# Hybrid decoder trunk on one Trainium2 core: packed strips with short picks, pairs grouped by shape, a bank for the third value turn, head statistics and root broadcasts handed over head by head

## The chip, the core and the metric

The kernel runs on one core of one Trainium2 chip. The metric is the time of one execution on the device in microseconds (us); lower is better. The core has five engines that work side by side and wait for each other through semaphores: TensorE (PE, with its weight loads PEld), VectorE (DVE), ScalarE (ACT), GpSimd (POOL) and SyncE (SP), which here only issues DMAs. ACT issues DMAs too. PE writes to PSUM, which has eight banks of 512 fp32 columns.

## What is computed

Two layers of a decoder trunk act on 256 prompt rows and 8x8 sample rows (together T=320 columns of the transposed activations). A layer has a half-step SwiGLU FFN, a token mixing stage, and another FFN, each between RMS norms. The mixing stage has 8 HGRN2 heads and 16 Mamba-2 heads, whose outputs are concatenated in front of one output projection:

```python
u = xn @ w_in
q, fr, iv, go, z, xbc, dt = jnp.split(u, PROJ_SPLITS, axis=-1)
# HGRN2: S_t = diag(exp g_t) S_{t-1} + k_t^T v_t ; o_t = S_t^T q_t
A = jnp.einsum('bhtk,bhsk,bhtsk->bhts', qc, kc, decay)       # lower triangle
o_intra = jnp.einsum('bhts,bhsv->bhtv', A, vc)
o_hg = _rmsnorm(o_hg, hg_norm_w) * jax.nn.silu(go)           # by head
# Mamba-2: h_t = exp(dt_t a) h_{t-1} + dt_t x_t B_t^T ; y_t = h_t C_t
scores = jnp.einsum('bthn,bshn->btsh', cc, bc) * Lm
y_intra = jnp.einsum('btsh,bshp->bthp', scores, xc * dtc[..., None])
o = jnp.concatenate([o_hg, y], axis=-1) @ w_out
```

The states of the 8 sample sequences come from HBM and go back to it, for each head.

## The kernel before, in words

*Dense products.* All weights are fp32 and are split in two fp32r parts: ACT copies RAW to WH (`split_hi`, L683), DVE subtracts to WL (`split_lo`, L1078), and `dense` (L1592) multiplies three times: WH by the high part of the activations, WH by the low, WL by the high. A weight unit holds 2048 columns; two slots of RAW, WH and WL alternate. A unit of 256 output columns takes 48 matmuls, a half unit (`half_unit`, L1631) 24. Every engine has its own program in a fixed order; `beside(place)` puts the half units of the next projections into the gaps of the mixing stage (PE fills banks 6 and 7, and ACT empties both after the second half).

*HGRN2, `hgrn(l, g)`, two groups of four heads.* The decayed triangle A is computed by a tree of block sizes 1 to 64. At each level DVE forms W from K, Q and the running products SUF and PRE (L1340 to L1345). PE multiplies W by itself in strips of 32 rows (`scores`, L1704; `STRIPS` names the strips), the two prompt tiles and the sample tile into three banks, b to b+2 with b=3*(i%2). DVE picks from the banks what belongs to the level by a mask (`pick`, L1279: COPY_PREDICATED into APR, 128x512 for each prompt tile, and into ASM, 64x256, for levels 0 to 3). PE's scores of level i wait for DVE's W of that level and for pick i-2. The value turns (VF to VTOK, L1718) use banks 4, 5 and again 4, so that the third stands behind ACT's copy of the first. After the tree W[:,1] is formed (L1355), and PE turns the keys (kturn, banks 0 to 2). Then for each head PE multiplies values by APR, S1 by W, and 64 rows of values by ASM (L1825 to L1828), the blocked queries by the sample states (L1834), and updates the states (L1845). The tail: sums of squares of the four heads (L1856), then half unit 13; root on ACT; broadcast of the roots by SEL (L1865) in two pairs into banks 4 and 5, each pair followed on DVE by one GO product of 640 columns (L1386), with half units 14 and 15 behind the pairs in the first group and none in the second.

*Mamba, `mamba(l)`, eight pairs of heads.* For pair i PE turns the eight sample states (L1958), forms their update (L1966), the prompt state products (L1974 to L1976), the running sums of the next pair (L1897, from 16 rows), the CM strips (L1985, 128x32), the inner product of DTX by ST and STS (L1994, 128x64 and 64x64 tiles), and adds the state part back (L1998, L2001), which waits for ACT's YX copies. POOL decays the states, DVE adds the update (ssm_new), SP stores the states and then fetches those of pair i+3 into the same slot of three (L488 to L499), in the order of its queue. POOL's CM copies, WX products and DVE's `weigh` stand ahead of the pairs.

## Time and profile before

| | |
|---|---|
| median of 3 runs | 1773.55 us (1773.19 to 1773.87) |
| the profiled execution | 1774.21 us, its span 1772.4 us |
| PE busy | 1721.6 us, 97%, 13858 matmuls |
| DVE busy | 1025.3 us, 58% |
| ACT busy | 781.9 us, 44% |
| POOL busy | 264.3 us, 15% |
| dense matmuls (L1595 to L1597) | 9582 |
| state fetch, 512 KB, median from issue to landing | 4.2 us |

Read it so: PE's busy share is high, so time can be won only where PE waits or where its own instructions take less. An fp32 matmul shows as two records. A row of the timeline merges equal instructions that follow each other; its first number is the start, the second the time until the last one's end, and the bracket gives the idle time before it and what ended it. Because matmuls overlap, the distance between the starts of two rows tells what a group cost, not its length.

### The profile page before, as it was taken

What the parts mean: (1) busy time and instruction counts of PE and PEld (TensorE: products, weight loads), DVE (VectorE), ACT (ScalarE), POOL (GpSimd) and SP (SyncE); (2) the same over time, 40 slices, a digit from 0 to 9 for tenths busy, and PEclk for the clock granted to TensorE, in tenths of its full rate; (3) what the DMA queues carried; (4) which work ended last, traced back from release to release, by engine and by line L of the source; (5) the groups of instructions that cost most, each with busy time, mean ns of one, the idle gap of its engine ahead of it and who ended that gap; (6) DMA issues with size and microseconds to landing.
All of it is one profiled execution on the core that took longest, in us unless ns stands there. A gap on an engine that the chain in (4) does not pass through costs nothing. (4 is left out here: it accounts for less than half of the span.)

```text
span 1772.4 us, 32082 instructions
## 1 busy us (share of the span) xinstructions
PE 1721.6 (97%) x13858; PEld 1631.5 (92%) x13858; DVE 1025.3 (58%) x1234; ACT 781.9 (44%) x936; POOL 264.3 (15%) x151
## 2 busy tenths in 40 slices
PE   8999999999999999999999999999989999999998
PEld 7999999988886999999999999998887869999998
DVE  5454346868688655453364453669596874644533
ACT  5444245433275454442354432543324653644423
POOL 0112000031315002110011110000404240011100
PEclk9999999999999999999999999999999999999999
DMA  5544443544444434444434444344535363345442
GB/s 157 161 144 142 157 130 119 156 149 132 141 148 135 150 116 146 148 157 144 154 109 158 148 142 152 113 143 140 154 120 172 113 189 121 118 142 161 146 143 77
DMA packets 237495, 250.32 MB, mean 141 GB/s; under 512 B 6936, under 2 KB 221664, under 8 KB 237398
## 3 DMA queue, kind: packets, MB, share of 16 engines
q1 hardware_dynamic: 199280, 230.18, 40.8%
q10 hardware_dynamic: 38118, 18.72, 3.8%
q8 instruction: 76, 1.25, 0.3%
q14 instruction: 21, 0.17, 0.0%
HBM read 228.36 MB, written 20.52 MB: 140 GB/s over the span
## 5 line engine op out<-in xcount | busy, mean ns | idle before, releaser
L1082 DVE TENSOR_TENSOR WL<-RAW,WH 128x2048 fp32r<-128x2048 f32 x200 | 466.8, 2334 | 413.7 <-ACT WH L681 413.3
L1595 PE MATMUL PS<-XH,WH 128*128 128x320 f32 x2140 | 677.8, 317 | 5.3 <-ACT KF L816 2.3
L1597 PE MATMUL PS<-XH,WL 128*128 128x320 f32 x2140 | 663.1, 310 | 0.0
L1596 PE MATMUL PS<-XL,WH 128*128 128x320 f32 x2140 | 662.9, 310 | 0.0
L681 ACT ACTIVATE WH<-RAW 128x2048 fp32r<-128x2048 f32 x200 | 382.5, 1913 | 522.1 <-PE PS L1597 521.9
L1595 PEld LDWEIGHTS PS<-XH,WH 128*128 128x128 f32 x2140 | 403.3, 188 | 30.9 <-issue 16.5
L1596 PEld LDWEIGHTS PS<-XL,WH 128*128 128x128 f32 x2140 | 403.6, 189 | 2.0 <-issue 0.2
L1597 PEld LDWEIGHTS PS<-XH,WL 128*128 128x128 f32 x2140 | 403.4, 189 | 0.0
L1595 PE MATMUL PS<-HH,WH 128*128 (+1 forms) x1054 | 329.2, 312 | 1.6 <-DVE XC L1494 1.4
L1597 PE MATMUL PS<-HH,WL 128*128 (+1 forms) x1054 | 325.7, 309 | 0.0
L1596 PE MATMUL PS<-HL,WH 128*128 (+1 forms) x1054 | 325.7, 309 | 0.0
L661 POOL TENSOR_TENSOR SR<-SG,RINV 128x640 f32<-128x640 f32 x44 | 105.9, 2407 | 759.3 <-ACT SG L767 715.3
L1595 PEld LDWEIGHTS PS<-HH,WH 128*128 128x128 f32 x1054 | 197.9, 188 | 5.0 <-DVE HL L1200 2.3
L1596 PEld LDWEIGHTS PS<-HL,WH 128*128 128x128 f32 x1054 | 197.9, 188 | 0.7
L1597 PEld LDWEIGHTS PS<-HH,WL 128*128 128x128 f32 x1054 | 197.8, 188 | 0.0
L1244 DVE TENSOR_TENSOR SG<-PS,RINV 128x640 f32<-128x640 f32 x44 | 36.3, 824 | 97.2 <-PE PS L1597 77.8
L1249 DVE TENSOR_TENSOR HF<-SR,PS 128x640 f32<-128x640 f32 x44 | 36.1, 821 | 96.0 <-PE PS L1597 64.8
L681 ACT ACT_TABLE_LOAD x20 | 25.7, 1283 | 74.3 <-PE PS L1597 74.3
L681 ACT ACTIVATE XB<-PS 128x512 f32<-128x512 f32 (+2 forms) x30 | 10.4, 408 | 86.4 <-PE PS L1597 86.4
L587 POOL TENSOR_TENSOR VM<-VTOK,BLK 64x512 f32<-64x512 f32 x16 | 28.0, 1749 | 136.1 <-ACT VTOK L681 136.1
L649 POOL TENSOR_TENSOR SIN<-SIN,DEC 128x1024 f32<-128x1024 f32 x16 | 39.7, 2480 | 42.1 <-PE PS L1958 42.1
L1283 DVE COPY_PREDICATED APR<-MASK,PS 128x512 f32<-128x512 uint8 x64 | 43.3, 730 | 0.0
(303 smaller groups left out, 1557.5 us busy)
## 6 DMA issues: line engine op xcount, KB each, us to landing
RAW<-w_in SPq DMA_DIRECT2D x52, 1024.0 KB, 5.2
RAW<-ffn_w_gate SPq DMA_DIRECT2D x44, 1024.0 KB, 5.3
RAW<-ffn_w_up SPq DMA_DIRECT2D x44, 1024.0 KB, 5.3
RAW<-ffn_w_down SPq DMA_DIRECT2D x44, 1024.0 KB, 4.9
RAW<-w_out SPq DMA_DIRECT2D x16, 1024.0 KB, 4.9
SIN<-state_ssm SPq DMA_DIRECT2D x16, 512.0 KB, 4.2
ssm_sample<-SIN SPq DMA_DIRECT2D x16, 512.0 KB, 4.8
SIN<-state_hgrn ACTq DMA_DIRECT2D x12, 512.0 KB, 4.3
```

The costliest lines, as they stand in the source:

```text
L587: nc.gpsimd.tensor_tensor(VM[:], *blocked(VTOK[0:NS, 2, h * KD:(h + 1) * KD], KD), ALU.mult).then_inc(vm_ready.sem, 1)
L649: nc.gpsimd.tensor_tensor(s[:], s[:], DEC[:, i % 2].rearrange("p (b o) -> p b o", o=1).broadcast_to([P, NB, P]), ALU.mult).then_inc(sdecay ...
L661: nc.gpsimd.tensor_tensor(SR[:, par], SG[:, par], RINV[:].rearrange("p (o t) -> p o t", o=1).broadcast_to([P, 2, T]), ALU.mult).then_inc(s ...
L681: return nc.scalar.activation(out, in_, ACT.Copy, scale=scale)
L1082: V.tensor_tensor(WL[:, slot, :], RAW[:, slot, :], WH[:, slot, :].bitcast(F32), ALU.subtract).then_inc(lo_ready.sem, 1)
L1244: V.tensor_tensor(SG[:, par], PS[:, 4 * par:4 * par + 2, 0:T], RINV[:].rearrange("p (o t) -> p o t", o=1).broadcast_to([P, 2, T]), ALU.mul ...
L1249: V.tensor_tensor(HF[:, par], SR[:, par], PS[:, 4 * par + 2:4 * par + 4, 0:T], ALU.mult).then_inc(h_ready.sem, 1)
L1283: q = V.copy_predicated(APR[:, n], MASK[:, i:i + 1, :].broadcast_to([P, HG, P]), PS[:, b + n, :].rearrange("p (h t) -> p h t", t=P))
L1595: pe.matmul(out, wh, hi, start=first, stop=False)
L1596: pe.matmul(out, wh, lo, start=False, stop=False)
L1597: return pe.matmul(out, wl, hi, start=False, stop=last_)
```

## The change

- Scores: the strips of all tiles of a level are written packed, 32 columns each (64 at the last level), into one bank. DVE picks levels 0 to 5 from it into a compact APC (256 and 128 columns) with a compact mask. ACT (`tops`) places APC's strips in APR and ASM, six copies, and copies the strips of the last two levels from PSUM itself, three copies. The picks of the last two levels leave DVE.
- The third value turn goes to bank 2; its wait and that of the level-1 scores are dropped. The key turns wait for ACT's copies instead.
- ASM, STS, and the rows above 64 of VTOK and DTX are zeroed by POOL, so that the sample products use all 128 rows.
- Tail: half of unit 13 goes ahead of the head statistics; roots are broadcast and multiplied head by head.
- Pairs: the product back of pair i moves behind the state turns of pair i+1; the state products go ahead of the update; the inner product is done in four strips of 32.
- Start: a compact mask is formed by four copies; two row loads share a semaphore.

```diff
-STRIPS = (*(tuple((j, 32 * j, 32) for j in range(4)) for _ in range(6)), ((0, 32, 32), (2, 96, 32)), ((0, 64, 64), (1, 64, 64)))
+STRIPS = (*(tuple((j, 32 * j) for j in range(4)) for _ in range(6)), ((0, 32), (2, 96)), ((0, 64), (1, 64)))
+TREE_END = 6
@@ POOL, hgrn
             nc.gpsimd.memset(ASM[:], 0.0).then_inc(hgz_ready.sem, 1)
+            nc.gpsimd.memset(APC[:], 0.0).then_inc(hgz_ready.sem, 1)
+            pool.wait_ge(hgz_ready.sem, hgz_ready.after(l, g * 5 + 4))
+            nc.gpsimd.memset(VTOK[NS:P, 2, :], 0.0).then_inc(hgz_ready.sem, 1)
...
@@ POOL, mamba, ahead of WX
+            pool.wait_ge(csturn_ready.sem, csturn_ready.after(l, 1))
+            pool.wait_ge(cm_ready.sem, cm_ready.after(l, 3))
+            nc.gpsimd.memset(DTX[NS:P, 2, :], 0.0).then_inc(cm_ready.sem, 1)
...
+            nc.gpsimd.memset(STS[NS:P], 0.0).then_inc(cm_ready.sem, 1)
@@ ACT, hgrn, called at i == 7
+        def tops(l, g):
+
+            act.wait_ge(picked.sem, picked.after(l, (g + 1) * TREE_END))
+            for j in range(4):
+                p = slice(32 * j, 32 * j + 32)
+                copy(APR[p, :, :, p]..., APC[p, 0:2]...).then_inc(apr_ready.sem, 1)
+            for j in range(2):
+                p = slice(32 * j, 32 * j + 32)
+                copy(ASM[p, :, p], APC[p, 2]).then_inc(apr_ready.sem, 1)
+            act.wait_ge(score_ready.sem, score_ready.after(l, g * 8 + 7))
+            for j in (0, 2):
+                ...
+            act.wait_ge(score_ready.sem, score_ready.after(l, g * 8 + 8))
+            copy(APR[0:64, :, :, 64:P]..., PS[0:64, 3, :]...).then_inc(apr_ready.sem, 1)
@@ DVE, constants
+        for j in range(4):
+            p = slice(32 * j, 32 * j + 32)
+            V.tensor_copy(MASKC[p], MASK[p, 0:TREE_END, p])
@@ DVE, pick
-            for n in range(2):
-                q = V.copy_predicated(APR[:, n], MASK[:, i:i + 1, :].broadcast_to([P, HG, P]), ...)
+            q = V.copy_predicated(APC[:, 0:2]..., MASKC[:, i:i + 1, :].broadcast_to([P, 2 * HG, 32]),
+                                  PS[:, b, 0:2 * HG * 32]...)
             if i < 4:
-                q = V.copy_predicated(ASM[:], MASK[0:NS, i:i + 1, 0:NS].broadcast_to([NS, HG, NS]), ...)
+                q = V.copy_predicated(APC[0:NS, 2], MASKC[0:NS, i:i + 1, :].broadcast_to([NS, HG, 32]), ...)
@@ DVE, hgrn
+                V.tensor_tensor(p2, p2, last(p1, m), ALU.mult).then_inc(tree_ready.sem, 1)
                 dve.wait_ge(score_ready.sem, score_ready.after(l, g * 8 + i))
-                V.tensor_tensor(p2, p2, last(p1, m), ALU.mult).then_inc(tree_ready.sem, 1)
-                pick(l, g, i - 1)
+                if i <= TREE_END:
+                    pick(l, g, i - 1)
...
-            pick(l, g, 7)
...
-            for j in range(2):
-                dve.wait_ge(obc_ready.sem, obc_ready.after(l, g * 2 + j + 1))
-                h = slice(2 * j, 2 * j + 2)
-                V.tensor_tensor(GO[:, h], GO[:, h], PS[:, 4:6, 0:T], ALU.mult).then_inc(gor_ready.sem, 1)
+            for h in range(HG):
+                dve.wait_ge(obc_ready.sem, obc_ready.after(l, g * 4 + h + 1))
+                V.tensor_tensor(GO[:, h], GO[:, h], PS[:, 4 + h % 2, 0:T], ALU.mult).then_inc(gor_ready.sem, 1)
@@ DVE, spans
-                dve.wait_ge(y_ready.sem, y_ready.after(l, i - 1))
+                dve.wait_ge(st_used.sem, st_used.after(l, i - 1))
@@ PE, hgrn
-            pe.wait_ge(vtok_ready.sem, vtok_ready.after(l, g * 3 + 1))
-            turn(PROJ[g][3][:], TURNS[2], 4, vturn_ready)
+            turn(PROJ[g][3][:], TURNS[2], 2, vturn_ready)
...
+            pe.wait_ge(apr_ready.sem, apr_ready.after(l, g * 9 + 8))
+            pe.wait_ge(vtok_ready.sem, vtok_ready.after(l, g * 3 + 3))
             for j, n in enumerate(TURNS):
                 turn(W[:, 1], n, j, kturn_ready)
             beside(8)
-            pe.wait_ge(picked.sem, picked.after(l, g * 8 + 8))
+            pe.wait_ge(apr_ready.sem, apr_ready.after(l, g * 9 + 9))
...
+            half_unit(l, unit(U_IN + 14 + 8 * g), 7, 1, range(0, 4))
             pe.wait_ge(sqo_ready.sem, sqo_ready.after(l, g * 4 + 4))
...
-            beside(13)
+            half_unit(l, unit(U_IN + 14 + 8 * g), 7, 1, range(4, 8))
...
+            for h in range(HG):
+                if h > 1:
+                    pe.wait_ge(gor_ready.sem, gor_ready.after(l, g * 4 + h - 1))
+                pe.matmul(PS[:, 4 + h % 2, 0:T], SEL[:, h], RTO[:], start=True, stop=True).then_inc(obc_ready.sem, 1)
+                if h % 2:
+                    beside(14 + h // 2)
@@ PE, mamba
-            pe.wait_ge(gor_ready.sem, gor_ready.after(l, 4))
-            by_columns(l, unit(U_IN + 23), (4, 5))
+            for s in range(2):
+                pe.wait_ge(gor_ready.sem, gor_ready.after(l, 7 + s))
+                half_unit(l, unit(U_IN + 23), 4 + s, s)
@@ PE, pairs, behind the state turns
+                if i:
+                    weighted_back(i - 1)
+                    pe.wait_ge(spn_ready.sem, spn_ready.after(l, i))
...
                 for n, (t0, tn) in enumerate(TILES):
+                    for j in range(4):
+                        c = 2 * i * HD + 32 * j
+                        q = pe.matmul(PS[32 * j:32 * j + 32, 0, t0:t0 + tn], DTX[:, n, c:c + 32],
+                                      ST[:, i % 2, n, j // 2] if n < 2 else STS[:, i % 2, j // 2], ...)
+                q.then_inc(st_used.sem, 1)
+            weighted_back(PAIRS - 1)
```

## Rows read from the trace of the kernel before

**Rows 1.** PE's timeline, first head group of layer 0. Columns: start, length, instruction, count, idle before.

```profile
326.72 0.99 PE L1711 MATMUL PS<-QF,KF 128*32 128x32 f32 x80
...
329.14 0.66 PE L1718 MATMUL PS<-IDENT,VF 128*128 128x128 f32 x4 [1.43 <-ACT VTOK L681]
...
333.24 0.99 PE L1711 MATMUL PS<-W 128*32 128x32 f32 x80
...
337.87 0.99 PE L1711 MATMUL PS<-W 128*32 128x32 f32 x80
...
368.36 1.53 PE L1718 MATMUL PS<-IDENT,W 128*128 128x128 f32 x12 [1.74 <-DVE W L1355]
```

**Rows 2.** The same view, second head group.

```profile
419.41 0.66 PE L1718 MATMUL PS<-IDENT,VF 128*128 128x128 f32 x4 [1.76 <-ACT VTOK L681]
...
423.57 0.99 PE L1711 MATMUL PS<-W 128*32 128x32 f32 x80
...
439.39 0.76 PE L1711 MATMUL PS<-W 128*32 128x32 f32 x64 [1.85 <-DVE W L1341]
...
449.43 0.70 PE L1711 MATMUL PS<-W 128*32 128x32 f32 x32 [1.17 <-DVE W L1341]
...
460.76 1.54 PE L1718 MATMUL PS<-IDENT,W 128*128 128x128 f32 x12 [1.95 <-DVE W L1355]
```

**Rows 3.** DVE's timeline, picks of a level.

```profile
332.62 1.36 DVE L1283 COPY_PREDICATED APR<-MASK,PS 128x512 f32<-128x512 uint8 x2
333.87 0.42 DVE L1286 COPY_PREDICATED ASM<-MASK,PS 64x256 f32<-64x256 uint8 x1
334.19 0.81 DVE L1340 TENSOR_TENSOR W<-KF,SUF 128x640 f32<-128x640 f32 x1
```

**Rows 4.** Timeline of PE and DVE, tails of the first and second group.

```profile
402.22 0.74 PE L1856 MATMUL PS<-SQO,ONES 128*32 128x320 f32 x8 [0.62 <-DVE SIN L1374]
...
501.87 0.81 DVE L1386 TENSOR_TENSOR GO<-GO,PS 128x640 f32<-128x640 f32 x1
...
504.99 0.42 PE L1595 MATMUL PS<-XH,WH 128*128 128x320 f32 x1 [0.91 <-DVE GO L1386]
```

**Rows 5.** PE's timeline, pair 3 of layer 0, to the start of pair 4.

```profile
555.87 1.04 PE L1958 MATMUL PS<-IDENT,SIN 128*128 128x128 f32 x8
...
558.23 0.39 PE L1975 MATMUL PS<-BTOK,WX 128*128 128x128 f32 x2
558.45 0.39 PE L1976 MATMUL PS<-HT,XC 128*128 128x128 f32 x2
558.77 0.81 PE L1897 MATMUL PS<-CUMT,IDENT 16*128 16x320 f32 x4
559.50 0.65 PE L1985 MATMUL PS<-HTS,CM 128*32 128x128 f32 x16
560.08 0.66 PE L1994 MATMUL PS<-ST,DTX 128*64 128x128 f32 x8
...
561.47 0.39 PE L1958 MATMUL PS<-IDENT,SIN 128*128 128x128 f32 x2
```

**Rows 6.** ACT's timeline at the first scores.

```profile
327.85 0.69 ACT L824 ACTIVATE GO<-PS 128x640 f32<-128x640 f32 x1
```

**Rows 7.** POOL's timeline ahead of the pairs.

```profile
530.80 1.91 POOL L632 TENSOR_TENSOR WX<-DTX,REM 128x1024 f32<-128x1024 f32 x1 [3.06 <-DVE DTX L1458]
```

**Rows 8.** Timelines of SP's queue and of PE, last pairs.

```profile
569.82 0.43 SPq L499 DMA_DIRECT2D ssm_sample<-SIN  x1
574.55 0.38 SPq L490 DMA_DIRECT2D SIN<-state_ssm  x1
...
578.67 0.50 PE L1958 MATMUL PS<-IDENT,SIN 128*128 128x128 f32 x3
```

**Rows 9.** Engines by stretch. Columns: us, busy by engine, granted clock, DMA share, GB/s.

```profile
462.20:465.60 3.40, 3.40 (x15) 3.40 (x15) 0.00 (x0) 1.05 (x3) 0.18 (x2) 0.51 0.59 176
```

**Rows 10.** PE's timeline at the start.

```profile
7.06 1.33 PE L1579 MATMUL PS<-IDENT,XROW 128*128 128x128 f32 x5 [1.33 <-DVE BLK L1127]
```

More of the change, by code:

```diff
@@ L193, in build @@
     FB, e = place("FB", [NS, 2, NB], F32, e)
+    MASK, e = place("MASK", [P, 8, P], U8, e)
     MS, e = place("MS", [P, DT_, T], F32, arena)
@@ L236, in build @@
     S2, e1 = place("S2", [P, HG, KD], F32, e1)
+    APC, e1 = place("APC", [P, 3, HG, 32], F32, e1)
     assert e0 <= at_hl and e1 <= at_hl + FT * T * 4
@@ L305, in build @@
     params_done = sig("params_done")
-    x_rows_in = tuple(sig(f"x_rows_in{n}") for n in range(3))
+    x_rows_in = tuple(sig(f"x_rows_in{n}") for n in range(2))
     bank_free = sig("bank_free", 6)
@@ L843, in values @@
                 act.wait_ge(vturn_ready.sem, vturn_ready.after(l, g * 3 + j + 1))
-                copy(VTOK[0:tn, n, :], PS[0:tn, 4 + j % 2, :]).then_inc(vtok_ready.sem, 1)
+                copy(VTOK[0:tn, n, :], PS[0:tn, (4, 5, 2)[j], :]).then_inc(vtok_ready.sem, 1)
         def newest_tap(l, q):
@@ L1629, in by_arrival, with half_unit @@
             q.then_inc(stat_ready.sem, 1)
-        def half_unit(l, u, bank, s):
+        def half_unit(l, u, bank, s, part=range(DT_)):
             slot, n, _ = u
             pe.wait_ge(lo_ready.sem, lo_ready.after(l, n) + 1)
-            for k in range(DT_):
+            for k in part:
                 q = dense(PS[:, bank, 0:T], slot, k * 256 + s * P, XH[:, k], XL[:, k], k == 0, k == DT_ - 1)
-            if s:
+            if s and part[-1] == DT_ - 1:
                 q.then_inc(unit_done.sem, 1)
@@ L1790, in hgrn @@
                 pe.wait_ge(w_ready.sem, w_ready.after(l, g * 16 + 2 * i))
-                if i == 1:
-                    pe.wait_ge(vtok_ready.sem, vtok_ready.after(l, g * 3 + 3))
-                else:
-                    pe.wait_ge(picked.sem, picked.after(l, g * 8 + i - 1))
+                if i > 1:
+                    pe.wait_ge(picked.sem, picked.after(l, g * TREE_END + i - 1))
                 if g == 1 and i == 7:
@@ L1827, in hgrn @@
                 pe.matmul(PS[:, h, P:SEQ], S1[:, h], W[:, 0, h, P:SEQ], start=False, stop=True, skip_group_check=True)
-                pe.matmul(PS[:, h, SEQ:T], VTOK[0:NS, 2, c], ASM[:, h], start=False, stop=False, skip_group_check=True)
+                if h == 0:
+                    pe.wait_ge(hgz_ready.sem, hgz_ready.after(l, g * 5 + 5))
+                pe.matmul(PS[:, h, SEQ:T], VTOK[:, 2, c], ASM[:, h], start=False, stop=False, skip_group_check=True)
                 if h == 0:
@@ L1948, in mamba, with weighted_back @@
             pe.wait_ge(dtx_ready.sem, dtx_ready.after(l, 3))
+            def weighted_back(i):
+                pe.wait_ge(yx_ready.sem, yx_ready.after(l, 4 * i + 4))
+                pe.matmul(PS[:, 0, P:SEQ], YX[:, 0].rearrange("p h d -> p (h d)"), IDENT[:], start=False, stop=True,
+                          skip_group_check=True)
+                pe.matmul(PS[:, 0, SEQ:T].rearrange("p (j c) -> p j c", c=2 * SL), YX[:, 1].rearrange("p h d -> p (h d)"),
+                          IDENT[:].rearrange("p (j c) -> p j c", c=32)[:, :, 0:2 * SL], start=False, stop=True,
+                          skip_group_check=True).then_inc(y_ready.sem, 1)
             for i in range(PAIRS):
@@ L1959, in mamba @@
                 q.then_inc(hts_turned.sem, 1)
+                if i:
+                    weighted_back(i - 1)
+                    pe.wait_ge(spn_ready.sem, spn_ready.after(l, i))
+                else:
+                    pe.wait_ge(ht1_ready.sem, ht1_ready.after(l, 1))
+                    pe.wait_ge(wx_ready.sem, wx_ready.after(l, 4))
+                pe.matmul(PS[:, 1, 2 * P:3 * P], WXB[:, cc], BTOK[:, 0, g * P:(g + 1) * P], start=True, stop=False)
+                pe.matmul(PS[:, 1, 2 * P:3 * P], WX[:, 1, cc], BTOK[:, 1, g * P:(g + 1) * P], start=False, stop=True)
+                pe.matmul(PS[:, 1, 0:P], XC[:, 10 + g, P:SEQ], HT1[:, cc], start=True, stop=True)
                 pe.wait_ge(bmk_ready.sem, bmk_ready.after(l, g + 1))
```

92 lines of the change are left out of this document (41 added, 51 removed).

## The prediction

> **What bounds the kernel now.** I read the profile's page first: TensorE (PE) is busy 97% of the span, so a microsecond counts only if PE waits in it, or if an instruction of PE itself gets shorter. About 80% of PE's matmuls are dense weight products whose number and shape stay the same. I therefore laid the PE timeline of the mixing stage side by side with DVE's and ACT's and looked for two things: bracketed idle times, and start-to-start distances longer than the work.
>
> First head group: PE waits 1.43 us for the copied value turn after the first scores, and 1.74 us before the key turns for DVE's last product [rows 1]. Between, a level takes 4.63 us (333.24 to 337.87), scores plus one dense half unit. Second head group: PE waits 1.76 us for the values, and three times for DVE's products, 1.85, 1.17 and 1.95 us [rows 2]. There DVE is the bound: in a level it spends 1.25 us on two wide picks (332.62 to 333.87) and 0.32 us on the sample pick (to 334.19) beside four products of 0.8 us that overlap a little [rows 3], together about PE's 4.63 us; it also splits the next weights in every other level, and for that PE then waits. Behind the trees PE waits 0.62 us for the head statistics, and in the second group 0.91 us for the last root product [rows 4]. In the pairs of the Mamba part PE hardly waits, yet pays about 0.1 us whenever the shape of its tile changes: 0.22 us from one 128x128 product to the next, 0.32 us to one of another shape [rows 5].
>
> **Part by part, for one layer** (the second shows the same waits; I double at the end).
>
> *Tree, first group.* The third value turn goes to a bank of its own, so the 1.43 us go. Next PE needs bank 6, which ACT empties with its SiLU until 328.54 [rows 6]; without the wait PE would be there at 326.72+0.92+0.41=328.05. Dense work starts at about 328.6 instead of 329.55: 0.95 us. The stalls for ACT's projections in the levels stay. At the end DVE has shed picks: a pick is now 256 columns for the prompt and 128 for the sample. From 1.25 us for 2x512 columns and 0.32 for 256, I take 0.33 and 0.18, so 0.51 instead of 1.57 us (1.06 less) in levels with a sample part, 0.33 instead of 1.25 in two others, and the last two picks leave DVE. That is 4x1.06+2x0.92+1.25 = 7.3 us before the last product, more than the wait of 1.8 us. Gain 0.95+1.8=2.8 us. The nine small ACT copies that place the strips (about 0.3 us each by width, 2.7 us) lie in ACT's gaps between projections (it is busy 44% of the span); only the last depends on the last scores, and PE has 3.7 us of dense work before it needs it. If that cover were gone, they would cost up to 2.7 us a group.
>
> *Tree, second group.* The wait for the values gives nothing by itself: the next scores start at 423.57 [rows 2], when DVE's first weighted pair is ready. DVE gets there about 1.1 us sooner, from the tail of the first group (0.75 us, below) and a last root product half as wide (0.37 us). PE waits 1.5 us there instead. From those scores to the key turns it took 460.76-423.57=37.2 us, with DVE never idle and PE idle for 1.85+1.17+1.95=5.0 us. DVE, less 7.3 us of picks, needs 29.9 us; PE, less its waits, 32.2 us, and I add 0.4 us in which ACT empties bank 6 behind the shorter scores. So 32.6 us, PE the bound: gain 4.6 us, plus the 1.1.
>
> *Tails.* Twelve dense matmuls (1.8 us) in front of the statistics cover the 0.62 us and cost one change of shape; with the cheaper hand-over from the product before, 0.75 us, counted above for the first group. The roots are ready 1.2 us after the statistics, and 1.8 us of dense work lie between. In the second group the tail hangs on DVE, whose convolution taps end at 501.87 [rows 4], so the 0.75 us is lost. Then: product of head 0 until 502.3, broadcast 2 until 503.2, product until 503.65, dense work from 503.7 instead of 504.99. Gain 1.3 us.
>
> *Head products.* The 64-row sample product becomes a 128-row one. One change of shape less in each of 8 heads, by [rows 5] 0.1 us and some of its own start: I take 0.15, 1.2 us in all (ends 0.8 and 1.6). Zeroed rows come from POOL: four more clears a layer, each 1 us or less, all waiting ahead of work that has time. The two in Mamba fall in the 3.06 us for which POOL idles before WX [rows 7].
>
> *Pairs.* A pair now takes 5.60 us (555.87 to 561.47) [rows 5]. With the inner product as 4 strips of 32 rows, shape by shape, I get: state transposes 0.88, products back 0.44, state products 0.77, sample update 1.06, running sums 0.74, CM strips 0.46, inner product 0.74: 5.1 us. Doubling the number of instructions of the inner product is cheap by the trace: the CM strips, 16 passes of them, take 0.58 us (559.50 to 560.08) [rows 5], four running at a time. The Trainium skill (TensorEngine Tiling (Array Packing), Instruction Overhead) speaks against it: each matmul has about 60 cycles of overhead. By it the twelve added passes would cost an estimated 0.3 us a pair, and most of the 0.5 us would be gone.
> But these 0.5 us are not PE's to keep. A pair's state goes back to HBM, and only then may the state three pairs on be fetched into its slot; both are in SP's queue in order. The store issued at 569.82 lets the fetch go at 574.55, 4.7 us later, and PE begins the last pair with that state at 578.67, another 4.1 us later, which is about what such a fetch takes (4.2 us, median of the profile) [rows 8]. Store, fetch issue and the next two issues make about 5.9 us a pair in SP's queue, above PE's 5.1 and above its 5.6 of today. So from the fifth pair on PE waits for states. The first pair also loses some 0.7 us, because the state products now stand before the sample update and POOL's last WX is not ready. The last pair ends 0.4 us later, since the product back waits for ACT behind everything else. Net I take -0.2 us a layer (ends -1 and +3).
> The Trainium skill (DMA: Bandwidth & Descriptors, Anatomy of one DMA) gives 2.0 us plus bytes/436 GB/s, an estimated 3.2 us for 512 KB. By it the loop would be shorter than a pair and the pairs would gain some 3 us a layer; the trace's 4.7 us decides.
>
> *Clock.* In each layer one stretch of 3.4 us runs at half the granted clock, 1.2 instead of 2.4 GHz, costing some 1.5 us. The one of the first layer follows the 1.95 us wait [rows 2, 9], that of the second layer a run of small products. The first cause goes, the second may hit anywhere: I credit 1.5 us for both layers together (ends 0 and 3; if PE's new waits for states bring more, -3).
>
> *Start.* Four copies for the compact mask stand before the constant that PE waits for at 7.06 [rows 10]: 4x0.17=0.7 us later. Folding the third row-load semaphore costs nothing: PE takes the second tile almost 2 us later.
>
> **Sum.** 2.8+1.1+4.6+1.3+1.2-0.2=10.8 us a layer, 21.6 for two; +1.5-0.7 gives 22.4 us. The profiled execution took 1774.21 us (span 1772.4), 0.66 above the median of 1773.55. 1774.2-22.4=1751.8; against the median 1751.1. I say **1751 us**.
>
> **Rivals.**
> 1. *The states keep up* (shorter DMAs once PE is faster). For: no wait of PE for a state is in the rows of before, and how long a store takes may depend on what runs beside it. Against: 4.7 and 4.1 us leave the last fetch no slack at all [rows 8]. Time: 1751-6.4=1744.6. Chance 0.12. This is also where the Trainium skill's DMA page, cited above, points.
> 2. *The picks don't get cheaper by their width*, because 32-column runs carry a cost each. For: no row shows such a shape. Against: 256 columns already cost 0.32 us against 0.63 for 512 (half of 1.25) [rows 3]. DVE then keeps waits as now in the second group, less the last two picks; 2.5 us a layer less: 1756. Chance 0.08.
> 3. *More stretches at half clock*, from the new waits of 1 to 2 us for states. Each 1.5 us [rows 9]; two in place of the one credited: 1755. Chance 0.10.
> 4. *Slower*: the placing copies on ACT hold up the key turns. PE's wait for the strips stands before the key turns in each of four groups, with everything dense queued behind. Their slack is about 3.3 us; to turn 22.4 us into a loss they would have to be 5.6 us later than that in each group, so 0.3 us a copy must become about 1.3 us. With 1.5 us a copy: 1780. ACT takes 0.69 us for 640 columns, more than twice the width of most of these copies [rows 6]. Chance 0.01.
> 5. *The reorder does nothing*, DVE staying on the path for a reason I missed: 1770. Chance 0.02.
>
> **How the numbers follow.** My case has 0.67; its own range, from the ends above, is 1747 to 1755. Two in ten outside: I stretch it to rival 1 and rival 2, 1744 to 1757. A measurement of this kernel can tell about 0.2% (3.5 us) from no change; all cases but 4 and a remainder lie beyond: faster 0.98, same 0.01, slower 0.01.
>
> **What would show it.** Right: no VTOK wait on PE's first-level turn; copy-predicated forms of 128x256 at about 0.42 us and none on APR; the waits of rows 2 reduced to one of about 1.5 us at the first weighted scores; key turns of the second group about 4.6 us nearer to those scores; dense work within 1.9 us of the end of DVE's taps; PE idle before the state transposes of pairs 5 to 7, ended by a DMA; and pairs as a stage as long as before. Wrong: pairs 5.1 us apart to the end (rival 1), picks of 0.6 us or more (rival 2), or PE waiting on ACT's APR copies (rival 4).

## The result, and where the time went

The changed kernel takes 1758.26 us (median of four runs, 1756.65 to 1761.56), beside 1773.71 us (1773.19 to 1774.66) of the kernel before: ratio 0.9913, 95% interval 0.9898 to 0.9928. It gained 15.4 us where 22.7 were forecast, and ended 1.3 us above the range of 1744 to 1757. The profiled execution is the slowest of the four, 1761.56 us with a span of 1759.7, so its ledger below holds some 3 us more than the median. The page, of which the first and third line stand here:

```profile
span 1759.7 us, 32468 instructions
...
PE 1715.4 (97%) x14050; PEld 1636.3 (93%) x14050; DVE 997.8 (57%) x1206; ACT 795.9 (45%) x972; POOL 265.9 (15%) x163
```

Busy shares tell little here: PE is at 97% in both kernels. The useful view is PE's timeline of both kernels, cut where the same instruction begins. "The clock" in it is a stretch at 1.2 GHz that one of the two executions has there and the other has not. Differences are after minus before, in us, from the profiled executions; "forecast" is the prediction's, its head products at half for each group.

```
stretch (first instruction to first instruction)      layer 0   layer 1   forecast a layer
start, to the WDT turn of layer 0                       +2.08        -       +0.7 (once)
first group: first scores to key turns                  -2.73     -2.84     -2.8
first group: key turns to weighted scores of group 2    -0.56     -0.57     -1.7
second group: weighted scores to key turns              -4.71     -3.01     -4.6
second group: key turns to the AT products              -3.55     -2.03     -1.9 (and the clock, 1.53, in layer 0)
AT products to the first state turns                    +1.84     +0.28      0   (the clock, 1.5, in layer 1 of before)
pairs, first state turns to the statistics              +0.49     +2.99     +0.2
behind them                                             -0.34      0.00      0
sum                                                    -12.66 (1772.36 to 1759.70)
```

**What came as forecast: the trees.** PE's timeline in layer 0 (columns as in [rows 1]) and DVE's groups by line, over the first tree:

```profile
363.07 1.09 PE L1747 MATMUL PS<-W 128*32 128x64 f32 x32
...
422.36 0.99 PE L1747 MATMUL PS<-W 128*32 128x32 f32 x80 [1.47 <-DVE W L1357]
...
454.84 0.49 PE L1754 MATMUL PS<-IDENT,W 128*128 128x128 f32 x3
```

```profile
L1320 DVE COPY_PREDICATED APC<-MASKC,PS 128x256 f32<-128x256 uint8 x6 | 2.6, 440 | 0.0
L1323 DVE COPY_PREDICATED APC<-MASKC,PS 64x128 f32<-64x128 uint8 x4 | 1.1, 286 | 0.0
```

The last scores have no wait, the three waits of [rows 2] have become one of 1.47 us (forecast 1.5), and 422.36 to 454.84 is 32.5 us (forecast 32.6). A pick takes 0.44 and 0.29 us start to end, and 0.33 and 0.20 us to the next start.

**What did not: four places.** (1) Behind the last head, PE still waits, ahead of the dense work that was to cover the wait. (2) In layer 1 it waits 1.61 us ahead of the turns of XC (in layer 0 a stretch at 1.2 GHz just before fills the same wait). PE, the first row from layer 0 and the second from layer 1, then ACT in layer 0:

```profile
400.74 0.41 PE L1630 MATMUL PS<-XH,WH 128*128 128x320 f32 x1 [0.62 <-DVE SIN L1410]
...
1385.20 0.44 PE L1954 MATMUL PS<-IDENT,XC 128*128 128x128 f32 x2 [1.61 <-ACT CO L696]
```

```profile
517.75 1.07 ACT L874 ACTIVATE XC<-ACC 128x1024 f32<-128x1024 f32 x1 [0.57 <-DVE ACC L1345]
518.71 0.41 ACT L875 ACTIVATE XC<-ACC 128x256 f32<-128x256 f32 x1
519.03 1.43 ACT L696 ACTIVATE CO<-PS 27x1536 f32<-27x1536 f32 x1
```

ACT empties the banks for the turns (CO) only behind its last SiLU, and that waits for DVE's last tap. The tap ended 12.3 us behind the first AT product before and ends 15.0 us behind it now: PE came forward by 9.5 us up to here, the last tap by only 6.8.

(3) In the second group of layer 1, in the midst of 80 score products:

```profile
1290.00 0.71 PE L1747 MATMUL PS<-W 128*32 128x32 f32 x59
1292.24 0.46 PE L1747 MATMUL PS<-W 128*32 128x32 f32 x20 [1.53 <-issue]
```

(4) In the pairs, a plain pair takes 4.86 us (forecast 5.1). PE in pair 1 of layer 0, to the start of pair 2:

```profile
536.22 1.09 PE L2005 MATMUL PS<-IDENT,SIN 128*128 128x128 f32 x8
...
540.42 0.62 PE L2044 MATMUL PS<-ST,DTX 128*32 128x128 f32 x16
540.86 0.29 PE L2044 MATMUL PS<-STS,DTX 128*32 128x64 f32 x8
541.08 1.09 PE L2005 MATMUL PS<-IDENT,SIN 128*128 128x128 f32 x8
```

But pair 4 takes 7.69 us. DVE, POOL and PE in it:

```profile
553.64 2.35 DVE L1511 TENSOR_TENSOR ST<-ST,GM 128x512 f32<-128x512 f32 x1
555.93 0.28 DVE L1514 TENSOR_TENSOR STS<-STS,GM 64x128 f32<-64x128 f32 x1
556.13 2.27 DVE L1117 TENSOR_TENSOR WL<-RAW,WH 128x2048 fp32r<-128x2048 f32 x1
558.33 0.53 DVE L1529 SCALAR_TENSOR_TENSOR XC<-XC,PAR,PS 128x320 f32<-128x320 f32 x1
```

```profile
553.52 1.94 POOL L664 TENSOR_TENSOR SIN<-SIN,DEC 128x1024 f32<-128x1024 f32 x1 [1.91 <-ACT DEC L1018]
```

```profile
559.01 0.32 PE L2044 MATMUL PS<-ST,DTX 128*32 128x128 f32 x4 [2.63 <-DVE XC L1529]
```

The products back of a pair now come in the next pair, so XC of pair 3, which waits for them, comes behind DVE's split of the weights, and PE waits for it. PE also waits 1.1 us for POOL's WX in pair 0 and 0.9 us for ACT's HTS in pair 2. The stretches by engine (columns as in [rows 9]), after:

```profile
530.50:584.40 53.90, 48.08 (x574) 38.14 (x573) 44.43 (x81) 31.66 (x82) 21.05 (x11) 0.97 0.54 157
1395.20:1451.50 56.30, 50.48 (x574) 40.38 (x573) 44.68 (x81) 31.66 (x82) 19.76 (x11) 0.91 0.50 151
```

and before:

```profile
538.20:591.50 53.30, 51.63 (x477) 36.29 (x476) 42.55 (x81) 31.63 (x82) 22.74 (x11) 1.00 0.55 159
1410.90:1464.10 53.20, 51.53 (x477) 36.18 (x476) 42.55 (x81) 31.62 (x82) 22.78 (x11) 1.00 0.54 159
```

PE works 48.1 us instead of 51.6 in layer 0 and idles 5.8. In layer 1 the granted clock is 0.91 of full (10.2 us of the stage run at 1.2 GHz), and PE's busy time is 2.4 us longer with it.

### The profile page after: what moved, and what is told of

It is laid out like the page before. It is cut to its first block, busy times and chain, and to the rows that moved or that the text cites. A ratio compares the mean times of both kernels' runs of the same rounds, so it can differ in the third digit from the quotient of the medians.

```text
span 1759.7 us, 32468 instructions
## 1 busy us (share of the span) xinstructions
PE 1715.4 (97%) x14050; PEld 1636.3 (93%) x14050; DVE 997.8 (57%) x1206; ACT 795.9 (45%) x972; POOL 265.9 (15%) x163
## 4 chain that ended last, share of the span: by engine, by line
PE 85%; DVE 7%; ACT 5%; issue 2%; POOL 0%; ACTq 0%; DVEq 0%
PE PS L1630 25%; PE PS L1632 25%; PE PS L1631 25%; ACT WH L696 1%; DVE ACC L1345 1%; DVE WL L1117 1%; PE PS L1882 1%; PE PS L1747 1%; PE PS L1663 1%; DVE MS L1257 1%; DVE X L1262 1%; PE PS L2022 1%; PE PS L2005 1%; PE PS L1871 1%; ACT ACC L869 0%
## 5 line engine op out<-in xcount | busy, mean ns | idle before, releaser
L664 POOL TENSOR_TENSOR SIN<-SIN,DEC 128x1024 f32<-128x1024 f32 x16 | 34.8, 2173 | 51.0 <-ACT DEC L1018 33.7
L582 POOL TENSOR_TENSOR SUF<-ONES 128x1280 f32<-128x1280 f32 x4 | 13.4, 3344 | 192.2 <-PE PS L1632 192.2
```

Of the source, the lines that this page charges most:

```text
L664: nc.gpsimd.tensor_tensor(s[:], s[:], DEC[:, i % 2].rearrange("p (b o) -> p b o", o=1).broadcast_to([P, NB, P]), ALU.mult).then_inc(sdecay ...
```

## The experiments

Each was timed beside the kernel before, whose median was 1773.6 to 1775.0 us from one timing to the next; so ratios are compared (interval in brackets), with after at 0.9913. Executions of one variant differ by 1 to 8 us, and most intervals overlap, so stages are read from the profiles, one execution for each kernel. Beside e9_pool_four, e10_best3 and e11_best4, two of the eleven executions of before took 1787 and 1790 us, which pulls these three ratios down and widens their intervals; by the medians they are 0.988, 0.988 and 0.987.

### The tail and the CO copy

e2_tail moves PE's first dense quarter; e5_co moves ACT's copy.

```
-            pe.wait_ge(snew_ready.sem, snew_ready.after(l, g * 4 + 4))
             half_unit(l, unit(U_IN + 14 + 8 * g), 7, 1, range(0, 4))
+            pe.wait_ge(snew_ready.sem, snew_ready.after(l, g * 4 + 4))
```

> After, with the first dense quarter of the tail moved ahead of the wait for VectorE's last state sum, in both groups of both layers. Theory: the 0.78 us that TensorE idles behind the last YT product is this wait and not the one for the squares, so 0.6 to 0.8 us a group come back, 2.4 to 3 us in all, the first group's surely, the second group's only where VectorE's taps don't end later. Rival (the time is waited behind the dense quarter all the same, since squares and taps follow the same sum on VectorE): below 0.5 us.

Measured: 1755.90 us, 0.9890 (0.9875 to 0.9905). From the third head to the statistics each of the four groups is 0.82 us shorter (13.75 us instead of 14.57). So the wait was the one for the state sum, as the theory says. But only in the first groups is the 0.82 us kept. In the second group PE then waits longer for one of DVE's products with the roots (layer 0, after and then e2_tail):

```profile
PE PS L1902 <- DVE GO L1421: 0.5, 1, 0.5
```

```profile
PE PS L1901 <- DVE GO L1421: 1.3, 1, 1.3
```

Key turns to AT products take 47.8 us as in after, and the stage behind is 0.3 us shorter (27.6 instead of 27.9). That makes 2.3 us in all; the medians differ by 2.4, and the intervals of the ratios overlap.

```
+            copy(CO[:]..., PS[0:27, 0:3, :]).then_inc(co_ready.sem, 1)
             act.wait_ge(xc_ready.sem, xc_ready.after(l, 4))
             conv_silu(l, 2)
-            copy(CO[:]..., PS[0:27, 0:3, :]).then_inc(co_ready.sem, 1)
```

> After, with ACT's copy CO (it empties banks 0 to 2) moved ahead of the last SiLU of the convolution, which waits for VectorE's taps. Theory (in the stage between the AT products and the first state transposes, TensorE now comes 1.8 us earlier and waits 1.6 us for CO, which stands on ACT behind the SiLU and so behind VectorE's last tap at 516.5; so the 1.8 us won in the tail are given back here): the wait goes, the stage from the AT products to the first state transposes is 26.1 us instead of 27.9 in both layers, 3 to 3.6 us in all. Rival (TensorE needs the last SiLU anyhow, for the transposes that follow): below 1 us in all. Rival (the lost time there is the half clock alone): no change.

Measured: 1756.85 us, 0.9900 (0.9885 to 0.9916). In layer 0 the stage from the AT products to the first state turns is 26.6 us instead of 27.9. What is left is a wait for the SiLU itself, in e5_co:

```profile
517.71 0.74 PE L1954 MATMUL PS<-IDENT,XC 128*128 128x128 f32 x5 [0.37 <-ACT XC L875]
```

In layer 1 a stretch at 1.2 GHz (CS turns 1.5 us later) hides the gain. So the theory holds with 1.3 us where it had 1.8, and the first rival is right for 0.5 us. With e2_tail's edit beside it (e10 below) the wait is gone: 26.04 us.

### The hole in the scores

e7_shift puts 34 products of 8 columns into PE's first wait; each shows as two records, as every fp32 matmul does.

```
+        for _ in range(34):
+            pe.matmul(PS[:, 5, 0:8], ONES[:], ONES[:, 0:8], start=True, stop=True)
```

> After, with 34 products of 8 columns put into TensorE's first wait, so that all its later instructions lie further on in its program; nothing else differs. Theory (the 1.7 us hole in the second head group of the second layer, which no semaphore explains, behind the 59th of 80 score records, is TensorE waiting for its own instructions: a 16 KB instruction transfer lands right then; it was behind the 37th where 22 records had been added ahead): the hole leaves this group of scores, shows up at the same count of records in the dense work before it or not at all, and 1 to 1.7 us come back, less up to 1 us at the start. Rival (it waits for data, or for a slot of VectorE): the hole stays behind the 59th record.

Measured: 1770.97 us, 0.9978 (0.9969 to 0.9988), some 12 us slower. PE's timeline at the start, and in the first group of layer 1, in e7_shift:

```profile
4.88 4.27 PE L1608 MATMUL PS<-ONES 128*128 128x8 f32 x20
...
1217.57 0.65 PE L1749 MATMUL PS<-W 128*32 128x32 f32 x51
1219.11 0.53 PE L1749 MATMUL PS<-W 128*32 128x32 f32 x29 [0.89 <-issue]
```

The price at the start was misjudged: 72 passes (68 new ones and 4 of after) take 0.21 us each, though they have 8 columns. PEld is busy for all of this time, so the loads of the 128x128 weights set it. The rows of x are turned at 20.1 us instead of 8.1. But the place moves: the group that had the hole takes 28.62 us from first weighted scores to the CROW turns instead of 30.32, a hole of 0.89 us stands a group earlier, and the second group of layer 0, 28.63 us in after, now takes 30.04. In e3_fill (below), where 22 records were added ahead of it, the same hole stands 22 records earlier, behind the 37th:

```profile
1291.49 0.53 PE L1747 MATMUL PS<-W 128*32 128x32 f32 x37
1293.71 0.65 PE L1747 MATMUL PS<-W 128*32 128x32 f32 x43 [1.70 <-issue]
```

So its place hangs on PE's own instruction count, not on data. In the twelve other variants, which keep the count up to there (or have it changed by one), it stands behind the 58th or 59th record. That it is the loading of instructions is likely, not shown: the page has a queue for them,

```profile
q8 instruction: 78, 1.28, 0.3%
```

so 16 KB each, and one such transfer runs from 1289.70 to 1290.84 in after, just where PE takes 59 products in 0.7 us; but it ends 1.4 us before PE goes on. The hole can cost more than its length: in e2_tail and e3_fill a stretch at 1.2 GHz stands right behind it (at 1291.5 and 1294.4), and the group takes 35.8 and 35.9 us from weighted scores to key turns instead of 34.2.

### The pairs

**Which wait binds?** e1_split takes the splits out of the way (ACT's ahead of the pairs, DVE's in four pieces behind XC of pairs 0 to 3). e3_fill leaves the wait but works through it, with eleven idle products (22 records, `hold_clock`). e4_pairs_old keeps the strips and restores the order inside a pair.

```
-                if i == 3:
-                    split_lo(l, ahead(unit(U_IN + 25)))
...
+                if i < 4:
+                    split_part(l, ahead(unit(U_IN + 25)), i)
```

> After, with the split of the weights behind the pairs taken out of their way: ACT's upper half before the first pair, VectorE's lower half in four pieces behind the products XC of pairs 0 to 3. Theory (the whole split stands ahead of XC of pair 3, which TensorE now waits for, and the wait brings a stretch at 1.2 GHz): the waits of 2.9 us in pair 4 and 0.9 us in pair 2 go, and the half-clock stretches at 560 and 1424 with them; pairs 4.9 us apart, the stage 41 to 43 us instead of 46.7, the kernel 7 to 12 us faster than after. Rival (the loop store, then fetch, of the states in SyncE's queue binds, as the prediction had it): TensorE waits for states from the fifth pair on, the stage stays at 45 us or more, 0 to 4 us in all. Rival (VectorE has no room for the pieces beside POOL): 0.3 to 0.6 us more in each of four pairs, 4 to 6 us faster.

```
+                if i == 4:
+                    hold_clock(7, 11)
                 pe.wait_ge(st_ready.sem, st_ready.after(l, 2 * i + 2))
```

> After, with 11 idle products (IDENT times IDENT, about 2.4 us) put into TensorE's wait of 2.6 to 2.9 us in pair 4, so that the wait stays but TensorE works through it. Theory (the wait costs its own length and, through the half clock behind it, 1.6 to 3 us more): the wait's length stays, the half-clock stretches at 560 and 1424 go, 3 to 5 us faster. Rival (those stretches come for another reason or cost nothing): same time as after, within 1 us.

```
+                (sample update)
                 pe.matmul(PS[:, 1, 2 * P:3 * P], WXB[:, cc], ...)
...
                 q.then_inc(st_used.sem, 1)
+                weighted_back(i)
-            weighted_back(PAIRS - 1)
```

> After, with only the order inside a pair as before (turns, sample update, state products, sums, strips, inner product, products back in the same pair); the strips stay. Theory (the reorder gives some 0.25 us a pair, and loses it all by XC of pair 3 and by the first pair's wait): no wait of 2.9 us in pair 4, pairs about 5.1 us apart, the stage 43 to 45 us, the kernel 3 to 7 us faster than after. Rival (the reorder is what saves, the strips nothing): the stage 46 us or more, time as after or slower.

Measured: e1_split 1759.32 us, 0.9913 (0.9899 to 0.9926); e3_fill 1762.65, 0.9927 (0.9914 to 0.9941); e4_pairs_old 1760.85, 0.9920 (0.9907 to 0.9934). None of the three is faster than after, so in all three the theory falls as to the time. In e1_split the wait in pair 4 is gone, and the stage is 53.1 and 53.0 us (after: 53.8 and 56.3), not the 2.9 us a layer shorter that the wait had cost, since others step in (PE's waits, layer 0):

```profile
PE PS L2052 <- DVE XC L1535: 1.5, 1, 1.5
PE PS L2013 <- DMA SIN<-state_ssm: 1.1, 1, 1.1
PE PS L2021 <- POOL WX L647: 1.1, 1, 1.1
```

In e3_fill the stretches at 560 and 1424 are gone. In layer 1 none is left in the pairs and the stage is 2.2 us shorter than in after (54.1 us), so there they did cost time. But in layer 0 others stand at 533 and 577 and make it 3.4 us longer (57.2 us), and the one behind the hole costs 1.7 us. Pairs 5 and 6 take 5.49 us each, waiting for XC: DVE's ST product takes 2.36 us in each of pairs 4 to 7. In e4_pairs_old pairs take 5.82 us, one like the other, with a wait of 0.5 us for the products back in seven of them:

```profile
PE PS L1991 <- ACT YX L696: 3.4, 7, 0.5
```

So the rival holds: in the old order the strips save nothing (the stage takes 54.3 us in both layers, 53.3 before), and it is the reorder that frees this wait.

**The shared operands and the loop of the states.** e6_add puts DVE's state sum ahead of its spans; e8_pool holds POOL's decay back; e9_pool_four adds a fourth buffer for the states in XL's space (i % 4 for i % 3, and the fetch of state i + 4 behind the store of state i).

```
+                V.tensor_tensor(s, s, PS[:, 2:4, :], ALU.add).then_inc(ssm_new.sem, 1)
                 if i + 1 < PAIRS:
                     spans(l, i + 1)
-                V.tensor_tensor(s, s, PS[:, 2:4, :], ALU.add).then_inc(ssm_new.sem, 1)
```

> After, with VectorE's sum of the state, SIN, ahead of its spans of the next pair, not behind them. Theory A (a loop binds the pairs: transposes of a state, update, sum, store, fetch of the state three pairs on, some 17 us for three pairs or 5.7 us a pair, of which 2.2 us are VectorE's spans standing ahead of the sum): state landings come 2 us earlier, no wait for a state is left, pairs that took 5.5 us in other runs take 4.9; by itself 0 to 3 us faster, since the 2.9 us wait for XC in pair 4 stays. Theory B (the spans are the tighter chain): TensorE waits longer for ST in every pair, 3 us slower or more.

```
                 pool.wait_ge(e_ready.sem, e_ready.after(l, 4 * i + 4))
+                if i:
+                    pool.wait_ge(st_ready.sem, st_ready.after(l, 2 * i + 2))
```

> After, with POOL's decay of a state held back until VectorE's two products with GM of the same pair are through. Theory (the two engines exclude each other on operands in SBUF, whoever begins first: with POOL 0.1 us ahead VectorE's product takes 2.3 us, with VectorE ahead 0.7): all ST products take about 0.7 us and the STS ones 0.3, the wait in pair 4 shrinks from 2.9 to 1.2 us or so (the split of the weights is still ahead of XC), 1.5 to 2 us a layer, 3 to 4 us in all. Rival (the loop over the states' stores and fetches takes it back): no more than 1 us, with waits for a state or for ACT in the pairs that follow.

> e8_pool, and a fourth buffer for the sample states, in the space of XL, which is free in the pairs; a state is fetched four pairs ahead of its use instead of three. Theory (with VectorE's products no longer starved, the loop over three buffers, transposes to sum 7.6 us, store 4.8, fetch 4.3, some 17 us for three pairs, is what holds pairs 4 to 7: in the second layer of e8_pool TensorE waits 4.2 us for states): no wait for a state is left, the pairs of the second layer 2 to 4 us shorter than in e8_pool, the first layer's 0.5 to 2 us. Rival (the loop only takes over where another wait stands just behind it): waits for XC or ST in the same places, 1 us or less.

Measured: e6_add 1772.58 us, 0.9993 (0.9983 to 1.0002): theory B holds. In pair 4 PE's wait for XC is 3.1 us, the stage of the pairs takes 61.1 and 59.8 us, and nearly the whole gain of the change is gone. e8_pool 1757.44 us, 0.9904 (0.9888 to 0.9920). DVE and POOL in pair 4 of e8_pool:

```profile
553.20 0.68 DVE L1513 TENSOR_TENSOR ST<-ST,GM 128x512 f32<-128x512 f32 x1
553.80 0.28 DVE L1516 TENSOR_TENSOR STS<-STS,GM 64x128 f32<-64x128 f32 x1
554.01 2.28 DVE L1119 TENSOR_TENSOR WL<-RAW,WH 128x2048 fp32r<-128x2048 f32 x1
```

```profile
554.25 3.79 POOL L666 TENSOR_TENSOR SIN<-SIN,DEC 128x1024 f32<-128x1024 f32 x1 [2.27 <-DVE STS L1516]
```

The ST product takes 0.68 us ahead of POOL, where it took 2.35 us begun 0.12 us behind it; POOL now takes 3.79 us, begun 0.24 us behind DVE's split. In after itself POOL's product takes 1.9 us alone and 2.4 us begun behind an ST product of 0.68 us. The Trainium skill (SBUF — State Buffer, Who interferes with whom) says that a VectorE instruction with two inputs in SBUF and a GpSimd instruction that reads SBUF exclude each other, and that the one issued first keeps the other out for its whole length; these rows agree. But the kernel gains only 0.8 us by the medians: the rival holds. In layer 0 the stage is 53.9 us as in after, with two stretches at 1.2 GHz (533 and 557) instead of one; in layer 1 the time saved is taken by the states. PE's waits in the pairs of layer 1, e8_pool:

```profile
PE PS L2007 <- DMA SIN<-state_ssm: 4.2, 4, 1.7
PE PS L2015 <- POOL WX L647: 1.1, 1, 1.1
```

and e9_pool_four, 1753.55 us, 0.9865 (0.9828 to 0.9902), layer 1:

```profile
PE PS L1635 <- ACT SP L701: 2.1, 1, 2.1
PE PS L2018 <- POOL WX L650: 1.1, 1, 1.1
PE PS L2038 <- ACT HTS L701: 0.9, 1, 0.9
PE PS L2049 <- DVE XC L1534: 0.9, 1, 0.9
```

No wait for a state is left, and from first to last state turn layer 1 takes 37.0 us instead of 40.3, layer 0 36.9 instead of 40.5. (The whole stage gains 3.6 us in layer 0 and only 0.4 in layer 1, where the 2.1 us for ACT's SP and a stretch at 1.2 GHz, at 1434.8, stand behind the last pair.) So the loop of turns, update, sum, store and fetch is real.

It binds without e8_pool's edit too. Layer 1 of e2_tail, e5_co and e7_shift has after's code in the pairs, no starved ST product behind the first pair (one in e5_co, in pair 5), and no stretch at 1.2 GHz. There PE waits for states before four or five of the last five pairs, up to 3.9 us in all. PE's waits in layer 1 of e2_tail and of e5_co:

```profile
PE PS L2004 <- DMA SIN<-state_ssm: 3.1, 4, 0.9
```

```profile
PE PS L2005 <- DMA SIN<-state_ssm: 2.2, 4, 0.8
```

The stage takes 53.3, 52.7 and 53.4 us in the three, as long as before. Where DVE's ST product falls just behind POOL's, as in both layers of after, the wait for XC comes first, and no wait for a state is seen; so too in layer 0 of e2_tail and e5_co and in both layers of e3_fill.

### Together

e10_best3 joins e1, e2, e5 and e8, puts MASKC's copies behind the constant, and the sample update first in pair 0; e11_best4 adds the four buffers. e12_best takes e1's part out again. e13_best_act has of e1's part only ACT's split ahead of the pairs, and e14_best_behind has in addition DVE's whole split behind XC of pair 3.

> After, with e1_split, e2_tail, e5_co and e8_pool together, MASKC's four copies behind the constant that TensorE waits for, and the sample update first in pair 0. Theory: start 1.1 us, tail 0.8 a group, CO 1.2 to 1.8 a layer, first pair 0.9 a layer, no waits for XC or ST; the three state buffers bind the pairs at about 5.6 us each from the fifth on. 8 to 11 us faster than after, about 1749. Rival (each wait removed is one that another takes over): no faster than e2_tail, 1756.

> e10_best3 with the four state buffers. Theory: all pairs 4.9 us apart, stage of the pairs 41 to 43 us, 3 to 5 us a layer faster than e10_best3: about 1741 to 1744. Rival (the states don't bind): as e10_best3.

> e11_best4 with both splits of the weights where after has them (ACT's in pair 1, VectorE's whole in pair 3): in e10 and e11 the four pieces cost waits of 2.5 to 2.9 us for VectorE's sums. Theory (the pieces fill VectorE, which has about 0.6 us a pair to spare, so each piece delays a sum): the waits for SIN go, 0.9 us for HTS in pair 2 and 0.9 us for XC in pair 4 come back, 0.5 to 1.5 us a layer less than e11_best4: 1747 to 1749. Rival: same as e11.

> e12_best with ACT's split ahead of the first pair. Theory: the 0.9 us for HTS in pair 2 go, in both layers, 1 to 1.8 us in all, unless the wait in pair 4 grows by as much. Rival (ACT is as late for HT1, and the first pair pays): no gain.

> e13_best_act with VectorE's whole split behind XC of pair 3 and not ahead of it. Theory (any 2.3 us on VectorE cost TensorE what exceeds VectorE's spare time of some 0.6 us a pair, wherever they stand): the wait for XC of 0.9 us turns into waits for ST or SIN of 1 to 2 us, no faster than e13. Rival (the order alone was the fault of the 2.9 us): 0.9 us a layer faster.

```
kernel            median us   ratio    interval            pairs, layer 0 / 1 (us)
before              1773.7    1                            53.3 / 53.3
after               1758.26   0.9913   0.9898 to 0.9928    53.8 / 56.3
e10_best3           1752.99   0.9861   0.9824 to 0.9898    53.3 / 54.8
e11_best4           1750.81   0.9857   0.9823 to 0.9892    52.2 / 52.6
e12_best            1745.50   0.9846   0.9833 to 0.9860    49.9 / 49.9
e13_best_act        1744.50   0.9838   0.9825 to 0.9852    49.0 / 49.0
e14_best_behind     1747.22   0.9849   0.9835 to 0.9862    50.8 / 50.8
```

Theory and rival of e10_best3 both miss: by the medians it is 5 to 6 us faster than after, not 8 to 11 and not 2 (the ratio, pulled down as said above, would make it 9). Its pieces of the split cost PE 2.5 us of waits for DVE's sums in layer 0 and 2.8 in layer 1, and in layer 1 it waits 3.6 us for states. In e11_best4 no wait for a state is left and the stage is 1.0 and 2.2 us shorter, less than the theory had, since the waits for the sums stay. They go with the pieces: e12_best is 4 to 5 us faster than e11_best4, more than expected. In e13_best_act the 0.9 us for HTS are gone as expected, 0.9 us a layer in the profiles; the times of the two kernels can't be told apart. Only one wait near 1 us is left between its first and last state turn:

```profile
553.65 0.64 PE L2053 MATMUL PS<-ST,DTX 128*32 128x128 f32 x16 [0.86 <-DVE XC L1533]
```

and e14_best_behind, without it, loses 2.9 us in pairs 5 and 6:

```profile
PE PS L2016 <- DVE SIN L1527: 1.2, 1, 1.2
```

So DVE's split of 2.3 us is paid in both places, as the theory says, but not equally. In a plain pair of e13_best_act DVE is busy for 3.9 of 4.86 us. Ahead of XC the split costs 1.1 us (pair 4 takes 5.92), behind XC 2.9 us, though DVE idles for 2.4 us there (551 to 566 us), waiting for PE's running sums. So the load alone does not set the price; the place counts for 1.8 us a layer. e13_best_act has the lowest median of all kernels, 29 us ahead of before and 14 ahead of the change. Its pairs:

```profile
528.50:577.50 49.00, 46.56 (x574) 36.53 (x573) 40.83 (x81) 29.83 (x81) 20.00 (x11) 1.00 0.59 173
1385.50:1434.40 48.90, 46.46 (x573) 36.42 (x572) 40.79 (x81) 29.94 (x81) 19.96 (x11) 1.00 0.60 174
```

## Why the prediction was right and wrong

The forecast was 22.4 us against the profiled execution, whose time fell by 12.65. The 9.8 us between, by steps:

- *Trees: right.* 2.73 and 2.84 us against 2.8 for the first group, 4.71 against 4.6 for the second in layer 0. In layer 1 1.7 us of it went into the hole of (3), which the prediction had no term for.
- *Tail of the first group: wrong, 1.1 us a layer.* "Twelve dense matmuls in front of the statistics cover the 0.62 us". The twelve stand behind the wait for DVE's last state sum, and it is this sum that PE was late for. I read the wait as one for the statistics, and did not look which line in the code the new dense work follows. e2_tail gives 0.82 us of it back. The other 0.3 us stand behind the statistics: from there to the second pair of root broadcasts PE takes 7.54 us, where before's 8.89 less the twelve dense matmuls (1.8) would be 7.1. What holds it there stays open.
- *Tail of the second group: right in itself* (2.02 and 2.03 us with half of the head products, against 1.9), *but not kept.* The step that failed is adding a local gain to the sum, for both layers, without asking what comes next on the path; the sum has no term for the stage between the AT products and the state turns, which puts it at nothing. CO, behind a SiLU, behind DVE's taps, was as late as before, and took 1.8 us back in each layer (e5_co, e10_best3).
- *Head products: right.* 0.19 us a head (7.56 against 7.94 us from the first product of YT to the third head's state scores, which is two heads), forecast 0.15.
- *Pairs as a stage: as forecast where the clock is full.* Forecast +0.2 us; +0.49 in layer 0, +2.99 in layer 1. Nearly all of the 2.99 comes from stretches at 1.2 GHz: they add 3.4 us (pairs 0, 1, 4 and 5 against the same pairs at full clock), of which a wait for XC that is 0.6 us shorter in pair 6 takes some back. Where no stretch falls into the pairs, the same code takes 52.7 to 53.4 us (layer 1 of e2_tail, e5_co and e7_shift), before 53.3.
- *A pair's own work: better than forecast.* A plain pair is 4.86 us, not 5.1: the inner product takes 0.66 us (forecast 0.74; 0.85 before), although its passes doubled. The prediction read the Trainium skill (TensorEngine Tiling (Array Packing), Instruction Overhead: about 60 cycles a matmul) as a price that twelve more passes add, so that most of the gain would be gone; this did not come. The 24 passes take 27 ns each, close to an estimated 25 ns for the page's 60 cycles at 2.4 GHz, where the 12 of before took 71 ns each.
- *The loop of the states: right, but not alone.* The loop, on which I put the whole loss, did not bind in this profile, and PE's idle time before the turns of pairs 5 to 7 that should have shown it is missing. Three waits, on DVE, ACT and POOL, came first, and the prediction had only POOL's (0.7 us; it is 1.1). This is the step that failed here: I moved the products back without listing what DVE has queued between y_ready of one pair and the next: its split of the weights, and an ST product that takes 2.35 us beside POOL. The loop does bind in layer 1 of the three kernels named above and of e8_pool, so rival 1 was wrong. Store and fetch of a state take 4.3 and 4.2 us in the median from issue to landing in the pairs of e1_split (layer 0). The prediction's estimate of 3.2 us by the Trainium skill (DMA: Bandwidth & Descriptors, Anatomy of one DMA) did not hold; the fit there is for DMAs on GpSimd's path, and these are issued by SyncE.
- *Start: 2.1 us instead of 0.7 in this execution.* The row turns begin 1.09 us later (four copies and their start, not 0.68); most of the rest goes with a half-clock stretch that ends at 24.3 us instead of 21.8. In e1 to e4 the same stage was -0.1 to +0.7 us.
- *Clock: the two stretches of before did go (3.1 us, not the 1.5 credited), and others took their place.* By the granted clock, before had two of 3.4 us behind its start, after has three of 3.4 and one of 6.8 us. So rival 3 came true in its count, though not behind waits for states, and the first of the four (at 505.6) costs nothing, since the wait for CO behind it is shorter by as much. In every other kernel's profile they lie elsewhere; of the other executions only the mean granted clock is on record (0.995 to 0.998 in after).

Rivals 2, 4 and 5 are out: picks of 0.44 us, no wait of PE on APR, and 15 us won.

So two steps of the sum failed, whatever the clock did: the tail of the first group (1.1 us a layer, credited to covering the wrong wait) and the missing term behind the second group's tail (1.8 us a layer, back into the wait for CO). Against the medians 7.3 us are missing, and these two steps are 5.9 of them. In the profiled execution the stretches at 1.2 GHz in the pairs and at the start, and the hole, come on top, some 6 us, less the 1.6 us that before's two stretches gave beyond the credit.

Not tried: the new pairs alone on the kernel before, and a kernel in which only the clock differs. What brings the stretches at 1.2 GHz and what makes the hole stay open.

## What to carry over

When PE is moved forward at one place, list for each following stage what it waits for there and how that chain stands in absolute time: a gain lasts only until the next chain that did not move. When a product is moved past a wait, read in the code which wait its new neighbours already stand behind, and on the engine that consumes it, what is queued between its old and its new moment. And an engine that is 80% busy in a loop is nearly full: an extra instruction of 2.3 us on DVE, which had 1.0 us a pair to spare, cost PE 1.1 us in one place and 2.9 us in another.

## What the hardware showed that I had not expected

- A hole of 1.5 to 1.7 us in PE's stream of small products that moves with PE's instruction count and not with the data (behind the 59th record, behind the 37th with 22 records more ahead, gone from its group with 68 more).
- A DVE product begun 0.12 us behind a POOL product takes 2.35 us; begun ahead of it, it takes 0.68 us. The same code falls into either order, from pair to pair and from kernel to kernel (twice in the pairs behind the first in after, eight times in e3_fill, never in layer 1 of e7_shift).
- Products of 8 columns cost 0.21 us a pass at the start, as much as those of 128 (0.20 us a pass in the row turns behind them): with a new weight load for each pass, the load sets the price. No granted clock is on record for this stretch.
- The executions of after and its variants spread more than those of before: 5 us among four of after, 1.5 us among four of before. That it is the waits, and the stretches at 1.2 GHz with them, is not shown.
